# Experts without TensorE matmuls on constants in the routing and ahead of the gate-ups

### What is the reference?

```python
aff = sigmoid(xt @ router)                    # (320, 32)
grp = argmax over 4 groups of (sum of the top 2 of aff + bias)
eidx = top 2 inside that group;  wts = aff[eidx] / sum
hg  = silu(xt @ w_gate[e]) * (xt @ w_up[e])   # 1024 -> 256
out = sum over e of gate[e] * (hg @ w_down[e])  # 256 -> 1024
x   = layer_norm(alpha * x + out)
```

### What was edited?

All calls of `idle_work` in the expert layer go: four matmuls ahead of the turning of the rows, six while VectorE picks, two after the counts, four after the slot map, and one ahead of each of the gate-ups 1 to 14. Nothing else differs, and no other matmul on constants takes their place.

```diff
-                    def idle_work(n, bank):
-
-                        for _ in range(n):
-                            pe.matmul(ps[:, bank, :], ident, C[:, 0:512], start=True, stop=True)
-
                     pe.wait_ge(ln_in, 16 * (2 * layer + 1))
                     turn_columns(pe)
-                    idle_work(4, 7)
...
                     logits(1)
                     logits(2)
 
-                    idle_work(6, 7)
                     pe.wait_ge(took_done, 1)
...
                     mm.then_inc(pos_done, 1)
-                    idle_work(2, 7)
...
                         slot_map()
-                        idle_work(4, 7)
                         turn_weights()
                         turn(w, 0)
                         gate_up(0)
                         turn(w, 1)
                         for j in range(PAIRS):
                             if j + 1 < LAST:
-                                idle_work(1, MAP)
                                 gate_up(j + 1)
```

### What did one profiled run look like?

How to read it: one execution, slowest core, us unless ns; L and a number is a source line. 1 busy time by engine, 2 the same in 40 slices (tenths; PEclk the granted TensorE clock), 3 DMA queues, 4 the chain that set the end, 5 groups by cost and what they waited for, 6 DMA issues and landing times. The chain is left out here.

```text
span 1243.8 us, 13958 instructions
## 1 busy us (share of the span) xinstructions
PE 1101.9 (89%) x4898; PEld 569.3 (46%) x4898; DVE 452.0 (36%) x1165; ACT 225.6 (18%) x525; POOL 145.7 (12%) x213
## 2 busy tenths in 40 slices
PE   6999995768999888999988698899899899998874
PEld 4777775547433363333333245455544633333321
DVE  0017775674654364122111542222102532121116
ACT  0101112221300122121111212221202212121112
POOL 0000000361000000111110013140000011111100
PEclk9999997885899978999999998999999799999988
DMA  5333267000055498999999667155216789999993
GB/s 222 135 135 133 91 266 282 1 5 31 6 202 221 196 417 332 424 421 423 424 423 418 230 265 225 56 186 217 70 66 269 293 330 424 422 425 422 422 382 125
DMA packets 54047, 311.96 MB, mean 251 GB/s; under 512 B 12963, under 2 KB 13859, under 8 KB 33123
## 3 DMA queue, kind: packets, MB, share of 16 engines
q1 hardware_dynamic: 42722, 298.56, 60.1%
q0 software_dynamic: 11264, 12.61, 3.0%
HBM read 300.61 MB, written 33.59 MB: 269 GB/s over the span
## 5 line engine op out<-in xcount | busy, mean ns | idle before, releaser
L1245 PE MATMUL ps<-ring,xsT 128*64 128x512 f32 x704 | 166.1, 626 | 21.8 <-DMA ring<-in_experts 17.5
L308 PE MATMUL ps<-XT,ring 128*128 128x320 f32 x640 | 175.4, 438 | 11.3 <-DMA ring<-in_w_in 11.3
L308 PEld LDWEIGHTS ps<-XT,ring 128*128 128x128 f32 x640 | 123.1, 193 | 63.1 <-issue 13.3
L1245 PEld LDWEIGHTS ps<-ring,xsT 128*64 128x64 f32 x704 | 55.7, 144 | 129.3 <-issue 120.5
L1604 DVE TENSOR_TENSOR work<-work,ps 128x256 f32<-128x256 f32 x32 | 13.5, 422 | 270.0 <-ACT work L1330 270.0
L1272 PE MATMUL ps<-ring,hT 128*64 128x512 f32 x352 | 80.4, 598 | 1.5 <-ACT hT L1334 0.9
L1245 PE MATMUL ps<-hi,xsT 128*64 128x512 f32 x320 | 72.3, 605 | 8.4 <-DMA hi<-in_experts 8.4
L1391 POOL DMA_INDIRECT y_dram<-ys,index x32 | 32.5, 1015 | 375.0 <-DVE ys L1636 358.1
L1383 POOL DMA_INDIRECT XT<-x_dram,index x32 | 33.0, 1030 | 337.2 <-DVE index L1533 300.8
L1153 PE MATMUL ps<-C 128*128 128x512 f32 x120 | 67.6, 683 | 0.0
L1330 ACT ACTIVATE work<-ps 128x256 f32<-128x256 f32 x32 | 12.3, 384 | 274.5 <-PE ps L1245 274.5
(11 more groups left out here) (323 smaller groups left out, 1403.7 us busy)
## 6 DMA issues: line engine op xcount, KB each, us to landing
ring<-in_experts SPq DMA_DIRECT2D x36, 2048.0 KB, 21.0
ring<-in_experts SPq DMA_DIRECT2D x60, 1024.0 KB, 22.5
hi<-in_experts SPq DMA_DIRECT2D x20, 2048.0 KB, 26.5
ring<-in_w_in SPq DMA_DIRECT2D x10, 2048.0 KB, 7.8
hi<-in_experts SPq DMA_DIRECT2D x20, 1024.0 KB, 27.3
ring<-in_latent SPq DMA_DIRECT2D x60, 256.0 KB, 4.1
ring<-in_w_out SPq DMA_DIRECT2D x4, 2048.0 KB, 15.3
ring<-in_state SPq DMA_DIRECT2D x4, 1024.0 KB, 8.7
```

The lines of the kernel that those rows point to most:

```text
L308: mm = pe.matmul(ps[:, q, 0:TOK], ring[:, u, k * 512 + q * P:k * 512 + (q + 1) * P], XT[:, k, :], start=(k == 0), stop=(k == KD - 1))
L1245: mm = pe.matmul(ps[e * SLOTS:(e + 1) * SLOTS, GU[p], :].rearrange("p (g f) -> p g f", g=2), xsT[:, p, k, e * SLOTS:(e + 1) * SLOTS], w[:, ...
```

### How fast was the old version?

| | |
|---|---|
| median of three runs | 1244.89 us |
| profiled execution, its own time | 1245.52 us |
| span of the profile | 1243.8 us |
| TensorE matmul busy | 1101.9 us (89%) |
| mean granted TensorE clock | 0.932 |
| matmuls on constants, L1153 | 120 instructions, 67.6 us busy |
| chain that ended last: DMA ring<-in_experts | 8% of the span |
| chain that ended last: PE L1245 (gate_up) | 6% |
| chain that ended last: PE L1153 (idle_work) | 1% |

### What did the forecast say?

Bounds: a chain of short steps from router to each layer's first gate-up, then the expert-weight stream. Terms: 2.6 + 2.5 + 2 + 2 - 2 = 7.1 us slower, giving 1252.0 us, range 1245.0 to 1260.0.

### Did it help?

New time over old: 1.005, so close to no change.

The kernel without the constants takes 1253.45 us (median of eight runs, 1249.82 to 1255.65) against 1246.84 us (eight runs, 1244.24 to 1249.90): ratio 1.005, 95% interval 1.0033 to 1.0067, that is 6.6 us slower.

A forecast was written before the change was run, and what follows sets the result against it.

The forecast's parts named there:

- The delay goes through to the end: Layer 1: weights restart only when half the first gate-up is done, so its delay reaches the kernel's end in full.
- The constants ahead of the later gate-ups are worth nothing: Expert stage: removing constant matmuls there only lengthens TensorE's wait for weights, as the weight stream is full; counted as nothing.
- The rival, that the chain of waits rightly counts the constants between experts: Between experts: constants cost 1% of the span, giving 1233 us if the clock held; faster by over 0.5% had chance 0.09.
- The 12 us: The chain of waits' 1% of the span for constants between experts, which would come back if the clock held.
- 2.6 us for layer 1's first gate-up: Layer 1's first gate-up: its 32 matmuls would take 9.67 us, as in layer 0, instead of 7.09.
- 2.5 us for the short TensorE steps in layer 1, less about 1 us back: Layer 1's routing: positions, slot map and turns at half rate add 2.5 us; removed constants return at most about 0.9.
- 2 us for layer 0's routing, less about 1 us back: Layer 0's routing: positions, slot map and turns at half rate add 2 us; removed constants return at most about 0.9.
- 2 us for lower clocks at the layers' ends after longer waits: Ends of the layers: longer waits lower the clock there, adding 2 us.

### Why was the prediction right?

**The cause.** The kernel got 6.6 us slower (1246.84 to 1253.45 us, ratio 1.005, 1.0033 to 1.0067) because, without the routing's constants, TensorE's granted clock stays at half rate through the rest of layer 1's routing and into its first gate-up, half of which the refill of the weight slots waits for. The granted clock from 988 to 996 us went from 1.00 to 0.50, and the weights restarted 50.4 us after VectorE's first sum of the layer, not 44.7. With the routing's constants taken out alone the kernel took 1254.91 us against 1246.43, a ratio of 1.0075 (1.0053 to 1.0096); with those ahead of the gate-ups taken out alone, 1246.33 us against 1246.43. Both the direction and the mechanism were forecast. That the sum of 7.1 us came so near the measured 6.6 is in part luck: its terms erred both ways, as told below.

**"The delay goes through to the end": right.** With eight more constants ahead of layer 1's first gate-up, and nothing taken out, the weights restarted 5.3 us later at full clock, and the kernel was 5.3 us slower by the medians (1251.71 against 1246.43 us) and 6.0 by the ratio (1.0048, 1.0031 to 1.0065). In the kernel before, the DMA share is 1.01 from 1005 us, when that gate-up is over, to 1200 us; with no pause to absorb it, a late start is a late end.

**"The constants ahead of the later gate-ups are worth nothing": right.** The Trainium skill, "TensorE: Matmul & The Clock Gate", section "HAM oscillation — how this bites in real kernels", tells of matmuls that run slow after each wait for a transfer and of the time this adds. The slowing is in the trace here: with these constants taken out alone, four gate-ups of layer 1 ahead of its last take 8.7 to 8.8 us in place of 7.1, after waits of 2 to 4 us for weights, where the kernel before has one. The added time is not, as 1246.33 against 1246.43 us shows: a gate-up that ends 1.7 us later only shortens the next wait.

**The rival, that the chain of waits rightly counts the constants between experts and the kernel would come to 1233 us: wrong.** The chain went from one TensorE instruction to the one before it, and so over constants, in a stretch where the DMA share was 1.01 and a gate-up load took 24 us from issue to landing in the median and 39 at most. That a load issued sooner there would only land as late, behind earlier ones, was not measured by itself; that the constants there were worth nothing was (1246.33 against 1246.43 us). The 12 us were misread, too: of the chain's 14 us on constants, 7.9 are the six while VectorE picks in layer 1, and only 6.4 stand between experts.

**2.6 us for layer 1's first gate-up: too much.** It took 8.99 us, 1.9 more than 7.09. The size had been taken from layer 0's first gate-up before (9.67 us), which also started at half clock but came to 1.00 later in its course. All of the 1.9 us lies ahead of the half-way mark.

**2.5 us for the short TensorE steps in layer 1, less about 1 us back: the step that was mis-sized.** The trace gives, up to the first gate-up: logits 0.7 us, which the prediction had not counted (their clock fell earlier, as the constants ahead of the turning of the rows were gone too); positions 1.5 (2.78 us for 1.27); slot map 1.2 (2.77 for 1.53); turns and the hand-over to the gate-up 1.2 (4.39 for 3.17); less 0.9 for constants that had held up the positions. Before rounding that is 3.8 us net, where the prediction had 1.5: the first gate-up begins 44.8 us after the layer's first sum and not 41.0. With the gate-up's 1.9 it makes the 5.7 us by which the weights restart later. The steps are small, but each stands between steps of other engines, and their sum is the whole delay: none overlaps.

The clock has two levels in these traces: from 980 us to layer 1's first gate-up it is 0.50 without constants and 1.00 with them, and a gate-up instruction of the kernel before took 592 ns in the median and 1117 at most. The Trainium skill's same page, section "What's actually happening", has just these two rates, half for an idle array and full for a busy one. On the two rates the trace agrees; but from 968 to 974 us of the kernel before, TensorE is busy all the time, nearly all of it with the logits, and the clock is 0.50. A stretch shows a value between them where the level changed inside it: 0.59 from 1003 to 1008 us without the constants is, in stretches of half a microsecond, 0.50 up to 1007 and 1.00 from 1007.5.

**2 us for layer 0's routing, less about 1 us back: near, as 0.75 us.** With the routing's constants taken out of layer 0 alone the kernel took 1247.76 us against 1246.31 (ratio 1.0010, 0.9995 to 1.0024), which by itself leaves zero open. Three traces without them end the layer 1.8 us later on average than four traces with them, but only 0.75 us of it is there at the second gate-up. Layer 0's first gate-up had started at half clock already, and the rows it waits for are gathered while weights still load (DMA share 0.66 from 463 to 470 us before): a first gather issued 2.6 us later became a turn of the rows only 0.6 us later. That turn, now at half rate, made the gate-up start 1.5 us later, and the gate-up itself became shorter (9.0 to 9.1 us for 9.7 to 9.9).

**2 us for lower clocks at the layers' ends after longer waits: about 0.9, in layer 0 alone.** Taking out the constants inside the stream cost nothing. In the three traces without the constants of layer 0's routing, counted from the layer's first sum, the weights of its last gate-up came 0.9 us later, while TensorE was done 0.8 us sooner, as the gate-up ahead of it took 7.09 us and not 8.48 to 8.77. So the last gate-up began after a wait of 3.9 us instead of 2.1 to 2.3, ran in 9.8 to 10.0 us, and added the other 0.9 us. Why the gate-up ahead of it ran at full clock in these three traces, after waits for weights of 1.9 to 2.5 us where the four had 2.5 to 3.6, was not tried. In layer 1 the last gate-up of the kernel before already took 9.75 us after a wait of 4.2, and the stretch from the second gate-up to the end changed by -0.7 to +1.4 us among the runs, without a pattern.

**What stays open.** With the routing's constants out of layer 1 alone the kernel lost 5.5 us by its ratio (4.2 by the medians), out of layer 0 alone 1.2 (1.5); together 6.7 (5.7) against the whole change's 6.6, but each interval is about 2 us either way. Out of both, with the constants ahead of the gate-ups kept, it lost 8.5 us by the medians; whether the constants inside the stream, kept there, make this worse by some 2 us, or whether this is spread, can't be told: the intervals overlap. The stretch between the layers' experts differs too, by up to 2.8 us among the seven traces, and not in step with which constants were out.

### What carries over to other kernels?

Work on constants in a waiting place is worth its clock only where the next real matmuls lie on the path: here that is the routing and the first gate-up, whose half-way mark releases the loads, and it is not the stream, where the transfers set the pace. Price it by the short steps as well as the big one: the short TensorE steps between other engines' steps lost twice as much, net, as the first gate-up (3.8 and 1.9 us). And where a chain of waits runs through an engine while the DMA share is 1.0, test the engine's share of the chain before counting on it: here none of the 6.4 us of constants between experts could be had back.

### What did the runs show of the hardware?

Constants in one place move the clock in a later one: in layer 1 the four ahead of the turning of the rows decided whether the turning ran at full rate (1.91 us for 16 instructions before, 3.65 after). Work on constants did not hold the clock through the logits that follow: from 968 to 974 us of the kernel before TensorE was busy all the time, nearly all of it with them, at a granted 0.50, and the last 32 instructions of the logits took 5.47 us in both kernels. At half rate the cost differed by shape: the 12 instructions of the slot map, of 32 columns, went from 1.53 to 2.77 us, a factor of 1.8, while the three turns of the weights went from 0.64 to 0.98 us, a factor of 1.5. Once the first gate-up without constants was under way the clock was back at 1.00, from 1008 to 1100 us, without any constants, and fell again after a wait for weights (0.84 from 1100 to 1111 us, after a wait of 4.1 us).
